# First attention of a two-layer decoder step: turns two steps behind the scores instead of one

## The diff under test

The lag of the turns behind the scores becomes two steps in the first attention as well, and the values follow at three. ScalarE's copies of the turned probabilities, its output copies and the sample outputs' high and low parts move one step later with them. Scores, maxima, exponentials and the scaling of the probabilities keep their step. Buffers and banks stay as they are.

```diff
-                n, lag = len(b["units"]), 1 if ng == 1 else 2
+                n, lag = len(b["units"]), 2
                 turn_values(b, nj - 2)
...
                     if ng == 1:
-                        if kind4 == S_:
-                            sample_high(i4)
-                        before = jobs_of(b, t - 1)
+                        kind5, i5 = unit_at(b, t - 5)
+                        if kind5 == S_:
+                            sample_high(i5)
+                        before = jobs_of(b, t - 2)
                         for k in before[0:1]:
                             copy_job(k)
                         for k in now[0:1]:
...
                         for k in before[1:2]:
                             copy_job(k)
-                        output(t - 2)
+                        output(t - 3)
...
-                    low = unit_at(b, t - (3 if ng == 1 else 4))
+                    low = unit_at(b, t - 4)
                     kind4, i4 = unit_at(b, t - 4)
                     if ng == 1:
                         for k in before[1:2]:
                             probs_job(k)
-                        if kind4 == S_:
-                            sample_low(i4)
+                        kind5, i5 = unit_at(b, t - 5)
+                        if kind5 == S_:
+                            sample_low(i5)
```

## What the kernel has to compute

```python
s_own = jnp.einsum('qhd,khd->qhk', q, k_own, preferred_element_type=jnp.float32) * ATTN_SCALE
s_own = jnp.where((kpos[None, :] <= qpos[:, None])[:, None, :], s_own, -jnp.inf)
p = jax.nn.softmax(jnp.concatenate([s_sel, s_own], axis=-1), axis=-1).astype(v_seq.dtype)
n_k = n_sel * MOBA_BLOCK
o = jnp.einsum('qhk,qhkd->qhd', p[..., :n_k], v_sel.reshape(qc, h, n_k, dh))
return o + jnp.einsum('qhk,khd->qhd', p[..., n_k:], v_own)
```

## Where the time went without the edit

| | before |
|---|---|
| median of 3 runs | 1401.53 us (1401.25 to 1402.19) |
| profiled execution | 1401.67 us, span 1400.0 us |
| TensorE matmul busy | 1380.6 us (99%) |
| VectorE busy | 477.9 us (34%) |
| ScalarE busy | 323.2 us (23%) |
| chain that ended last | TensorE 95%, VectorE 2%, ScalarE 1%, DMA 1%, issue 1% |

### Profiler output for the unedited kernel

One profiled execution on the slowest core, in us unless ns is written; L12 is line 12 of the kernel. 1 busy time (PEld: TensorE's weight loads), 2 busy tenths in 40 slices (PEclk: granted clock), 3 DMA queues, 4 the chain that ended last, 5 costly groups with the idle time before them and its releaser, 6 DMA issues.

```text
span 1400.0 us, 35239 instructions
## 1 busy us (share of the span) xinstructions
PE 1380.6 (99%) x15943; PEld 836.9 (60%) x15943; DVE 477.9 (34%) x1014; ACT 323.2 (23%) x625; POOL 176.1 (13%) x220
## 2 busy tenths in 40 slices
PE   9999999999999999999999999999999999999998
PEld 7986999999998563453353353353354354354345
DVE  7976666654599650110320320120120120120121
ACT  6546544344463650001001001001001001001000
POOL 5623220000165621000000000000000000000100
PEclk9999999999999999999999999999999999999999
DMA  8958895445654389999999999999999999999994
GB/s 270 319 188 297 263 354 191 145 124 166 224 206 164 131 325 407 413 417 418 409 417 420 408 418 420 410 417 420 409 418 420 407 419 419 410 418 420 395 419 162
DMA packets 146426, 471.60 MB, mean 337 GB/s; under 512 B 9760, under 2 KB 81824, under 8 KB 117472
## 3 DMA queue, kind: packets, MB, share of 16 engines
q1 hardware_dynamic: 138544, 439.48, 80.2%
q0 software_dynamic: 7728, 29.82, 5.8%
HBM read 451.17 MB, written 18.09 MB: 335 GB/s over the span
## 4 chain that ended last, share of the span: by engine, by line
PE 95%; DVE 2%; ACT 1%; issue 1%; DMA 1%; SPq 0%; DVEq 0%; ACTq 0%
PE psum L1235 41%; PE psum L1274 21%; PE psum L371 9%; PE psum L372 9%; PE psum L373 9%; PE psum L939 1%; PE psum L924 1%; PE psum L1007 1%; PE psum L967 1%; DMA raw<-in_w_qkv_a 1%; PE psum L986 1%; DVE p_b L1730 0%; PE psum L874 0%; DVE wlo L367 0%; PE psum L863 0%
## 5 line engine op out<-in xcount | busy, mean ns | idle before, releaser
L1235 PE MATMUL psum<-wexp,xg 128*32 128x512 f32 (+1 forms) x6144 | 579.2, 539 | 0.0
L1235 PEld LDWEIGHTS psum<-wexp,xg 128*32 128x32 f32 x6144 | 199.4, 110 | 375.0 <-issue 373.4
L1274 PE MATMUL psum<-wexp,act 128*32 128x256 f32 x5376 | 291.5, 379 | 0.0
L2116 DVE TENSOR_TENSOR am<-sg,psum 128x512 f32<-128x512 f32 (+1 forms) x48 | 26.9, 616 | 714.4 <-issue 484.9
L1274 PEld LDWEIGHTS psum<-wexp,act 128*32 128x32 f32 x5376 | 174.7, 110 | 117.1 <-issue 3.1
L371 PE MATMUL psum<-hh,whi 128*128 128x288 f32 x696 | 207.3, 298 | 0.0
L372 PE MATMUL psum<-hl,whi 128*128 128x288 f32 x696 | 205.3, 295 | 0.0
L373 PE MATMUL psum<-hh,wlo 128*128 128x288 f32 x696 | 205.1, 295 | 0.0
L367 DVE TENSOR_TENSOR wlo<-raw,whi 128x2048 fp32r<-128x2048 f32 (+1 forms) x66 | 144.8, 2194 | 52.5 <-ACT whi L363 52.4
L371 PEld LDWEIGHTS psum<-hh,whi 128*128 128x128 f32 x696 | 130.8, 188 | 5.6 <-issue 3.7
L372 PEld LDWEIGHTS psum<-hl,whi 128*128 128x128 f32 x696 | 130.9, 188 | 0.1
(11 more groups left out here) (305 smaller groups left out, 1061.2 us busy)
## 6 DMA issues: line engine op xcount, KB each, us to landing
wexp<-in_w_moe SPq DMA_DIRECT2D x224, 1024.0 KB, 12.6
wexp<-in_w_moe SPq DMA_DIRECT2D x128, 768.0 KB, 11.8
raw<-in_w_gu_dense SPq DMA_DIRECT2D x22, 1024.0 KB, 5.2
wexp<-in_w_moe SPq DMA_DIRECT2D x32, 512.0 KB, 13.3
raw<-in_w_qkv_a SPq DMA_DIRECT2D x12, 1024.0 KB, 12.0
raw<-in_w_down_dense SPq DMA_DIRECT2D x16, 704.0 KB, 4.6
raw<-in_w_q_b SPq DMA_DIRECT2D x6, 1024.0 KB, 5.0
h_rows<-zeros POOLq DMA_DIRECT2D x14, 384.0 KB, 10.1
```

The source lines that it names most:

```text
L1235: ins = nc.tensor.matmul(ps[NG * part + r][32 * j:32 * j + 32, 0:wd], xg[:, r, 32 * k:32 * k + 32], wexp[:, q % RING, wd * j:wd * j + wd], ...
L1274: ins = nc.tensor.matmul(ps[6 + r // 2][32 * j:32 * j + 32, 256 * (r % 2):256 * (r % 2) + 256], act[:, r, 32 * kk:32 * kk + 32], wexp[:, q ...
L2116: V.tensor_tensor(am[:, r, 0:wd], sg[:, r, 0:wd], ps[NG + r][:, 0:wd], ALU.mult).then_inc(sem("gated_up"), 1)
```

## Forecast, written ahead of the run

TensorE sets the pace, waiting briefly for the softmax. Middle gains about 1.7 us, fill nothing, end loses about 0.7 us: net 1.0 us; the clock adds 0.4 us on average; predicted 1400.2 us, range 1397.2 to 1402.4.

## Measured

The edit hardly moved the run time (+0.17%).

The changed kernel is slower: median 1403.42 us (1401.69 to 1405.19, 20 runs) against 1401.38 us for the kernel before (20 runs). The ratio is 1.0017, 95% interval 1.0011 to 1.0023. Taken again in a later session it was 1404.12 us against 1401.54 us, ratio 1.0020, interval 1.0011 to 1.0029.

The account below looks back on a forecast made before the run.

Parts of the forecast that it names:

- the fill: Start of the first attention's pipeline: gains nothing; its 0.65 us of idle and the 0.67 us wait come back.
- the end: Last two pairs, turned back to back through one PSUM bank: one step more, one copy wait of about 0.7 us.
- the waits in the middle: Around 124 us: 1.03 us of idle, and one more wait of at most 0.7 us, go; about 1.7 us gained.
- the clock: Low clock over 124 to 132 us costs up to 1.7 us; denser work keeps it up: chance a quarter.
- The strongest other side: Fill and end each a wait more (0.7 us), low clock repeats (1.7 us): about 1403.6 us; slower by over 0.2%: 0.13.

## Review

### Why the prediction was wrong

The prediction was 1400.2 us, 1.3 us faster than the kernel before, within 1397.2 to 1402.4 us; measured were 1403.42 us, 2.0 us slower than the kernel before (1401.38 us).

**Main cause.** TensorE stands 6.3 us in waits in the first attention instead of 3.8 us. Of the 6.3 us, 5.0 us hang on where an operation stands in the order of VectorE and ScalarE, and not on how far the turns lag the scores. The longer lag removed the waits for the probabilities, but it brought TensorE to the next of those places sooner, and it added a step to the fill (the first turns, before the pipeline runs) and to the end. Place by place, in us (before from its profiled execution, after from one without a low clock in this stretch):

| TensorE's waits | before | after | forecast of the change |
|---|---|---|---|
| fill | 0.32 + 0.67 + 0.29 = 1.28 | 1.88 + 0.82 = 2.70 | 0 |
| around the third sample unit's values | 0.56 + 0.69 = 1.25 | 1.40 | -1.03 |
| turn after the last pair's scores | 0.70 | 0.92 | -0.7 |
| end | 0.58 | 0.67 + 0.58 = 1.25 | +0.7 |
| sum | 3.81 | 6.27 | -1.0 |

The waits of the kernel before, in TensorE's timeline (the wait of 0.67 us, ahead of the turn at 104.34 us, is shown with the kernel before):

```profile
103.13 0.44 PE L967 MATMUL psum<-cst,p_a 128*128 128x128 f32 x2 [0.32 <-DVE p_a L1751]
...
106.02 0.41 PE L967 MATMUL psum<-cst,p_a 128*128 128x128 f32 x2 [0.29 <-ACT pt_a L1365]
...
124.34 0.44 PE L967 MATMUL psum<-cst,p_a 128*128 128x128 f32 x2 [0.56 <-DVE p_a L1751]
...
125.58 0.42 PE L999 MATMUL psum<-vtok_a,spn_a 32*32 32x128 f32 x8 [0.69 <-ACT pt_a L1365]
...
140.23 0.44 PE L967 MATMUL psum<-cst,p_a 128*128 128x128 f32 x2 [0.70 <-DVE p_a L1751]
...
148.97 0.87 PE L986 MATMUL psum<-pt_a,vtok_a 128*64 128x256 f32 x8 [0.58 <-ACT pt_a L1365]
```

The sum grew by 2.5 us; 0.5 us of it came back because the first sample unit's values took 1.96 us there, against 2.49 us in the profile before (TensorE stands 0.6 us inside them there; for what, no run shows). That leaves 2.0 us; at an equal clock the runs are 1.6 to 2.2 us apart.

- **The step that failed: the waits in the middle were to go, 1.7 us.** They grew by 0.4 us (1.95 to 2.32). The prediction took them all for waits on the softmax, which a longer lag hides. The one of 0.69 us ahead of the third sample unit's values was never that. The values wait for the one PSUM bank that all sample outputs use, until VectorE has taken the second sample unit's low part (the output less its rounded high part) out of it. The change moved that low part one step later together with the values, so the distance stayed, and VectorE reaches it only behind the probabilities of the fifth pair. In all eight profiles of the case the values start 0.1 us after it ends: 125.58 after 125.48 us before, 128.43 after 128.32 us with the change. With ScalarE's copies put ahead of its exponentials (1404.65 us), TensorE came sooner and waited 2.83 us for a start at 128.32 us. With the low part alone made one step earlier the wait fell to 0.26 us; the kernel took 1401.80 us, and 1403.15 us in a later session, there 1.1 and 1.2 us faster than the change at an equal clock.
- **The other middle waits were for probabilities, and only one of them went.** The 0.56 us ahead of the fourth pair's turn is gone. After the last pair's scores, 0.70 us for the seventh pair's probabilities became 0.92 us ahead of the fourth sample unit's turn, for a copy that ScalarE makes only after two exponentials. With the copies put ahead that wait was gone too.
- **The fill: the mechanism was right, the size was off.** The forecast said that the fill gains nothing, and for the right reasons (keys copied by VectorE after the sample unit's sum, a copy behind exponentials on ScalarE). It took the waits to come back as large as before (its 0.65 and 0.67 us count 0.33 us of one wait twice; by the rows they are 1.28 us with a third wait of 0.29 us). They became 1.4 us larger, since the work that used to stand between them, the first sample unit's turn and the first pair's values, now comes after them. With the copies ahead alone, the second sample unit's scores started 0.15 us sooner relative to the first pair's; with the keys ahead of the sum as well, and the two other edits, 0.95 us sooner (6.19 against 7.14 us).
- **What the terms add up to.** The fill makes 1.4 us of the miss and the middle 2.1 us (1.7 forecast as gain, 0.4 lost); less the 0.5 us on the first sample unit's values, and with the 0.4 us hoped for from the clock, that is 3.4 us; 3.2 us lie between 1400.2 and 1403.42 us. These terms come from single executions, and the runs' lower clock is not in them, so the agreement is not closer than half a microsecond.
- **The end was right, its size in part by luck.** One copy wait of about 0.7 us was forecast; 0.67 us was measured. The 0.7 us had been read off a row that names a copy, but that row is the wait for the low part. With the early part of the output projection put between the last two pairs' turns the wait went, and the kernel took 1402.52 us.
- **The clock was left open, and it went the other way.** The hope of 1.7 us for a clock kept up by denser work was counted as 0.4 us. The mean granted clock of the runs was 0.9981 after (20 runs) and 0.9984 before (32 runs of another session); side by side in one session it was 0.9978 and 0.9985. Times 1400 us, that is 0.4 and 1.0 us lost. Whether the longer waits bring the low clock is not shown.
- **The strongest other side** was put at 1403.6 us, by a wait more in the fill, a second one at the end and a longer low clock (1.7 us), against 1.0 us gained. That the time came so close is luck. The fill was real, at 1.4 us instead of 0.7; the end cost no second wait, the clock 0.4 to 1.0 us, and the gain in the middle did not come.

With the three places mended (copies, projection, low part) and the keys copied ahead of the sum, the kernel took 1400.96 us, ratio 0.9994 (0.9985 to 1.0003), not told apart from before. One wait of 1.40 us for the low part was still in it. What a deeper pipeline would bring with that one gone too was not tried.

### What to carry to other kernels

Before a pipeline is made deeper, ask of every wait whether it hangs on the distance between two stages or on a place in another engine's program; here a longer lag helped only the first kind, and brought the engine sooner to the second. A buffer that units hand from one to the next (here one PSUM bank for all sample outputs) keeps its wait if producer and consumer are moved by the same step. The step of lag was paid here in the fill and at the end: 1.4 and 0.7 us with these twelve units, as much as the 1.95 us of waits in the middle could have given.

### What the runs showed of the hardware

The clock fell in some executions and not in others, at the same place of the same program. The two profiled executions of the change, by windows of 1 us around the second sample unit's scores (busy us of PE, PEld, DVE, ACT, POOL, then clock, DMA share, GB/s):

```profile
107.00:108.00 1.00, 1.00 (x16) 0.50 (x12) 0.97 (x7) 0.54 (x3) 0.00 (x0) 0.69 0.99 352
108.00:109.00 1.00, 1.00 (x14) 0.42 (x8) 0.78 (x6) 1.00 (x5) 0.00 (x0) 0.50 1.06 402
109.00:110.00 1.00, 1.00 (x12) 0.21 (x4) 0.82 (x4) 0.65 (x3) 0.00 (x0) 0.50 1.05 395
```

```profile
107.00:108.00 1.00, 1.00 (x22) 0.52 (x16) 0.82 (x6) 1.00 (x5) 0.00 (x0) 1.00 1.07 408
108.00:109.00 1.00, 0.46 (x8) 0.00 (x0) 0.78 (x5) 1.00 (x5) 0.00 (x0) 1.00 1.03 389
```

In both TensorE had stood 1.88 us just before. In the first the granted clock then went to 0.50, which is 1.2 of 2.4 GHz; in the second it stayed at 1.00 there and fell ahead of the experts instead (0.93 and 0.64 over 508 to 516 us). The Trainium skill, "TensorE: Matmul & The Clock Gate", section "What's actually happening", says that the gate has only these two states; the 0.50 and 1.00 of these windows agree. The same section of the Trainium skill says that the same kernel shows other numbers of slow matmuls from run to run, and says it of a kernel's start; these two executions show such a difference in the middle of a kernel.

A low clock did not cost what its row says. In the rows of the windows over 104 to 112 us it takes (1 - 0.92) x 4 + (1 - 0.65) x 4 = 1.7 us of TensorE's time in the first execution. The stretch from the first pair's scores to the last pair's values was only 0.8 us longer than in the second (50.75 against 49.97 us), because the slow scores filled the 0.82 us for which TensorE otherwise stood.
